# Two 64-wide halves of the TensorE array for the attention and recurrent-head matmuls, and the scores issued inside a weight piece

## The edit

- `scores`: one call per head pair for both heads. Head e's keys and queries lie in the 64 rows e of the array; `kcur` loses its zero half, and the second head's scores go to banks TA and TB (`TAB`). The call moves from steps 0 and 1 into the middle of piece 0, after its fourth slice, and waits there for `vn_ready` and for `o_ln` of the head before.
- `attend`: one call in step 4; each head writes its own 64 output rows, from 64 stationary columns.
- Levels: each chunk of 64 by itself, 64 stationary columns and 32 moving ones, on alternating column halves; DVE masks 128 columns in place of 256 and adds in two halves of the partitions.
- State times query: two matmuls of 64 stationary columns in place of one of 128.
- DVE: `soften(0)` moves behind `finish` and the reciprocal of step 0, `soften(1)` ahead of `normalise(0)` in step 1. `turn_probs(0)` waits for the second head's scores to have been read.

The semaphore counts follow (`E["scores"]`, `E["pv"]` and `E["pv_out"]` now count head pairs); those hunks and the renamed `keep` tile are left out below.

```diff
@@ -151,12 +151,12 @@
              ("vec_rows", [P, 4, P], F32), ("partial", [P, 3, T], F32), ("mods_low", [P, 4, 2, T], F32)],
             [("kvT", [P, 4, T], F32), ("v_nat", [P, TT, 4 * CHUNK], F32)],
             [("o_raw", [P, 2 * HEADS, T], F32),
-             ("kcur", [P, 2, T], F32), ("vcur", [P, TT, P], F32), ("prob", [P, 2, TT, 256], F32),
-             ("probT", [P, 2, TT, P], F32), ("qa", [P, T], F32), ("iraw", [P, T], F32), ("qh", [P, T], F32),
+             ("kcur", [P, T], F32), ("vcur", [P, TT, P], F32), ("prob", [P, 2, TT, 256], F32),
+             ("probT", [P, 2, 2, TT, P], F32), ("qa", [P, T], F32), ("iraw", [P, T], F32), ("qh", [P, T], F32),
              ("zf", [P, T], F32), ("gh", [P, T], F32), ("key", [P, T], F32), ("cum", [P, T], F32),
              ("ex", [P, T], F32), ("rx", [P, T], F32), ("vn", [P, TT, P], F32), ("kdn", [P, TT, P], F32),
              ("dif", [P, 2, T], F32), ("eb", [P, T], F32), ("qb", [P, T], F32), ("S", [P, T], F32),
-             ("state", [P, NCH, P], F32), ("xlev", [P, 2, T], F32), ("keep", [P, T], F32),
+             ("state", [P, NCH, P], F32), ("xlev", [P, 2, T], F32),
              ("lev_mask", [P, 6, CHUNK], F32), ("dist", [P, 192], F32), ("band", [P, 192], F32),
              ("bias_t", [P, 192], F32)],
             [("o_lo", [P, 2 * HEADS, T], F32R), ("o_hi", [P, 2 * HEADS, T], F32R), ("merged", [P, KT, T], F32)],
@@ -273,7 +274,8 @@
         A = [ps(f"acc_bank{i}", [P, T]) for i in range(3)]
         SC = ps("two_banks", [P, 2 * T])
         SC0, SC1 = SC[:, 0:T], SC[:, T:2 * T]
-        TA, TB, PB = ps("bank_ta", [P, T]), ps("bank_tb", [P, T]), ps("bank_pb", [P, T])
+        TAB, PB = ps("bank_tab", [P, 2 * T]), ps("bank_pb", [P, T])
+        TA, TB = TAB[:, 0:T], TAB[:, T:2 * T]
         KV_BANKS = [A[0], A[1], A[2], PB]
         OUT_BANKS = [[A[0][:], A[1][:], A[2][:], PB[:]], [SC0, SC1, TA[:], TB[:]]]
         TURN_BANKS = [TA[:], TB[:]]
@@ -627,11 +629,13 @@
                 w_h, w_l = w_pair(g, looped)
                 return piece(w_h, kt), piece(w_l, kt)
 
-            def block_piece(g, it, gp, o, mov_hi, mov_lo, k0, first, last, operand=None):
+            def block_piece(g, it, gp, o, mov_hi, mov_lo, k0, first, last, operand=None, between=None):
 
                 pe.wait_ge(lo_ready, g + 1 + it * gp)
                 wh, wl = weights(g, 8, gp)
                 for k in range(8):
+                    if between is not None and k == 4:
+                        between()
                     if operand is not None:
                         pe.wait_ge(operand, k0 + k + 1)
                     mm = three(o, (wh[:, k, :], wl[:, k, :]), (mov_hi[:, k0 + k, :], mov_lo[:, k0 + k, :]),
@@ -741,33 +745,27 @@
                     for i in range(TT):
                         t = pe.transpose(TA[:, i * P:(i + 1) * P], iraw[:, i * P:(i + 1) * P], ident[:])
                     t.then_inc(E["vT_done"], 1)
-                    scores(0, v)
                 elif step == 1:
-                    pe.wait_ge(E["s_taken"], both(v, 0))
-                    scores(1, v)
+                    pass
                 elif step == 2:
                     if first:
                         pe.wait_ge(E["q_ready"], 1)
                     turn_probs(0, v)
                 elif step == 3:
-                    attend(0, v)
                     turn_probs(1, v)
                 elif step == 4:
-                    attend(1, v)
-                    pe.wait_ge(E["pT_own"], both(v, 1))
+                    attend(v)
                     pe.wait_ge(E["kd_ready"], v)
                     for i in range(TT):
                         t = pe.transpose(TA[:, i * P:(i + 1) * P], dif[:, 0, i * P:(i + 1) * P], ident[:])
                     t.then_inc(E["kdT_done"], 1)
                 elif step == 5:
                     pe.wait_ge(E["kdn_ready"], v)
-                    pe.wait_ge(E["s_taken"], both(v, 1))
                     for ch in range(NCH):
                         lo = CHUNK * (ch % 2)
                         t = pe.matmul(chunk_sum(ch), kdn[lo:lo + CHUNK, ch // 2, :],
                                       vn[lo:lo + CHUNK, ch // 2, :], start=True, stop=True)
                     t.then_inc(E["U_done"], 1)
-                    pe.wait_ge(E["pT_prev"], both(v, 1))
                     for i in range(TT):
                         t = pe.matmul(TB[:, i * P:(i + 1) * P], key[:, i * P:(i + 1) * P], qh[:, i * P:(i + 1) * P],
                                       start=True, stop=True)
@@ -785,40 +783,45 @@
                             pe.wait_ge(lev_kept, level(v, u - 2, 6))
                         xv = level_view(xlev[:, u % 2, :], m)
                         nb = CHUNK // m
-                        for i in range(TT):
-                            t = pe.matmul(bank[:, i * CHUNK:(i + 1) * CHUNK], xlev[:, u % 2, i * P:(i + 1) * P],
-                                          xv[:, i * nb:(i + 1) * nb, 1, :], start=True, stop=True)
+                        for ch in range(NCH):
+                            i, lo = ch // 2, CHUNK * (ch % 2)
+                            t = pe.matmul(bank[lo:lo + CHUNK, i * 32:(i + 1) * 32], xlev[:, u % 2, ch * CHUNK:(ch + 1) * CHUNK],
+                                          xv[:, ch * nb // 2:(ch + 1) * nb // 2, 1, :], start=True, stop=True)
                         t.then_inc(lev_done, 1)
                 elif step == 9:
                     pe.wait_ge(lev_kept, level(v, 6, 6))
-                    pe.wait_ge(E["pv_out"], both(v, 1))
+                    pe.wait_ge(E["pv_out"], v)
                     for i in range(TT):
                         for ch in (2 * i, 2 * i + 1):
-                            pe.matmul(PB[:, ch * CHUNK:(ch + 1) * CHUNK], state[:, ch, :],
-                                      qb[:, ch * CHUNK:(ch + 1) * CHUNK], start=ch % 2 == 0, stop=False)
+                            for d in (0, CHUNK):
+                                pe.matmul(PB[d:d + CHUNK, ch * CHUNK:(ch + 1) * CHUNK], state[:, ch, d:d + CHUNK],
+                                          qb[:, ch * CHUNK:(ch + 1) * CHUNK], start=ch % 2 == 0, stop=False)
                         t = pe.matmul(PB[:, i * P:(i + 1) * P], vn[:, i, :], S[:, i * P:(i + 1) * P], start=False, stop=True)
                     t.then_inc(E["oT_done"], 1)
                 else:
                     pe.wait_ge(E["sq_ready"], v)
                     pe.matmul(TB[:], ones[:], dif[:, 1, :], start=True, stop=True).then_inc(E["ss_done"], 1)
 
-            def scores(e, v):
+            def scores(v):
+
                 pe.wait_ge(E["qa_ready"], v)
                 pe.wait_ge(E["kcur_landed"], v * 32)
-                if e == 0:
-                    pe.wait_ge(d_order, (v - 1) * ORD)
+                pe.wait_ge(d_order, (v - 1) * ORD)
+                pe.wait_ge(E["vn_ready"], v)
+                pe.wait_ge(E["o_ln"], v - 1)
                 for i in range(TT):
                     k0 = 0 if i == 0 else 64 * (2 * i - 1)
                     width = P if i == 0 else 192
-                    t = pe.matmul(SC[:, i * 256 + 256 - width:(i + 1) * 256], qa[:, i * P:(i + 1) * P],
-                                  kcur[:, e, k0:k0 + width], start=True, stop=True)
+                    for e, bank in enumerate((SC, TAB)):
+                        rows = slice(CHUNK * e, CHUNK * e + CHUNK)
+                        t = pe.matmul(bank[:, i * 256 + 256 - width:(i + 1) * 256], qa[rows, i * P:(i + 1) * P],
+                                      kcur[rows, k0:k0 + width], start=True, stop=True)
                 t.then_inc(E["scores"], 1)
 
             def turn_probs(e, v):
                 pe.wait_ge(E["prob"], both(v, e))
                 if e == 0:
-                    pe.wait_ge(E["r_ready"], v - 1)
-                    pe.wait_ge(E["vn_ready"], v)
+                    pe.wait_ge(E["s_taken"], both(v, 1))
                 else:
                     pe.wait_ge(E["pT_own"], both(v, 0))
                     pe.wait_ge(E["pT_prev"], both(v, 0))
@@ -828,20 +831,17 @@
                     t = pe.transpose(TB[:, (i - 1) * P:i * P], prob[:, e, i, 0:P], ident[:])
                 t.then_inc(E["pT"], 1)
 
-            def attend(e, v):
-                pe.wait_ge(E["pT_own"], both(v, e))
-                pe.wait_ge(E["pT_prev"], both(v, e))
+            def attend(v):
+                pe.wait_ge(E["pT_own"], both(v, 1))
+                pe.wait_ge(E["pT_prev"], both(v, 1))
                 pe.wait_ge(E["vcur_landed"], v * 32)
-                if e == 0:
-                    pe.wait_ge(E["vn_ready"], v)
-                    pe.wait_ge(E["o_ready"], v - 1)
-                else:
-                    pe.wait_ge(E["pv_out"], both(v, 0))
+                pe.wait_ge(E["o_ready"], v - 1)
                 for i in range(TT):
-                    t = pe.matmul(PB[:, i * P:(i + 1) * P], vcur[:, i, :], probT[:, 0, i, :], start=True, stop=i == 0)
-                    if i:
```

(84 more changed lines are left out.)

## The program it belongs to

```python
# SEQ 512, D_MODEL 2048, 16 attention heads of 64 (4 key/value heads), window of 2 chunks + own, CHUNK 64
# 8 recurrent heads (HGRN2) of 128 keys x 128 values
h = rms_norm(x, pre_mix_norm) * (1.0 + sc1) + sh1
q_a, k_a, v_a, f_b, q_b, i_b, g_b, gate_a, gate_b = jnp.split(h @ w_in, split_idx, axis=-1)
# attention, per chunk of 64 queries and band of 128 keys:
s = jnp.einsum('bcqhgd,bckhd->bchgqk', qc, kb) * 64 ** -0.5 - slopes * dist
m = jnp.maximum(s.max(axis=-1), sink)
p = jnp.exp(s - m[..., None])
probs = p / (p.sum(axis=-1) + jnp.exp(sink - m))[..., None]
y_a = jnp.einsum('bchgqk,bckhd->bcqhgd', probs, vb) @ w_branch_a
# recurrent heads, per chunk of 64, all float32:
b = jnp.cumsum(log_f, axis=2)
decay = jnp.exp(where(causal, b[t] - b[s], -inf))
out = einsum('bhts,bhsv->bhtv', einsum('q,k,decay'), v) + einsum(q * exp(b), state)
state = exp(b_last) * state + einsum(k * exp(b_last - b), v)
y_b = (rms_norm(out) * silu(g_b)) @ w_branch_b
x = x + g1 * rms_norm((sigmoid(gate_a) * y_a + sigmoid(gate_b) * y_b) @ w_out, post_mix_norm)
...   # then the feed-forward half with a width-3 convolution
```

## The kernel as it stood

| what | value |
|---|---|
| time, median of 3 | 2816.24 us (2814.35 to 2816.27) |
| profiled execution: its own time, its span | 2817.47 us, 2816.0 us |
| granted clock of TensorE, mean over the span | 0.991 of full speed |
| PE, DVE, ACT busy, whole span | 98%, 67%, 38% |
| PE, DVE, ACT busy, 600 to 700 us (in the head steps) | 100.00, 71.84, 45.53 of 100 us |
| one cast of a piece to its high part (L592, ACT) | 1050 ns, mean of 305 |
| one low part of a piece (L598, DVE) | 1223 ns, mean of 305 |
| starts of the transposes of `iraw` (L742) in two heads one after the other | 616.77 and 690.47 us, so 73.7 us a head |
| PE's `vn` transposes end; ACT copies them | 617.2 us; 621.53 to 622.09 us |

### Its profile

One profiled execution on the slowest core, in us unless ns is written; L12 is line 12 of the kernel. 1 busy time (PEld: TensorE's weight loads), 2 busy tenths in 40 slices (PEclk: granted clock), 3 DMA queues, 4 the chain that ended last, 5 costly groups with the idle time before them and its releaser, 6 DMA issues.

```text
span 2816.0 us, 43641 instructions
## 1 busy us (share of the span) xinstructions
PE 2748.8 (98%) x15886; PEld 2424.7 (86%) x15886; DVE 1882.4 (67%) x2524; ACT 1063.4 (38%) x1428; POOL 101.9 (4%) x189
## 2 busy tenths in 40 slices
PE   5999999999999999999989999999999999999998
PEld 5788888888788888878868999999999998888886
DVE  7857777777765666545567788888888884334334
ACT  4344444444622222232343444444444443223223
POOL 0030000000000000002210000000000000000000
PEclk9999999999999999999989999999999999999999
DMA  9942222222277777726653443434343435523222
GB/s 360 314 120 73 79 77 77 76 82 81 62 216 211 214 214 218 209 97 225 227 162 108 128 131 104 130 104 130 104 130 104 129 91 195 215 97 98 97 97 105
DMA packets 454225, 400.80 MB, mean 142 GB/s; under 512 B 21595, under 2 KB 378226, under 8 KB 451456
## 3 DMA queue, kind: packets, MB, share of 16 engines
q1 hardware_dynamic: 430064, 340.83, 40.7%
q0 software_dynamic: 14176, 54.69, 5.5%
q10 hardware_dynamic: 9904, 4.26, 0.6%
HBM read 378.73 MB, written 20.99 MB: 142 GB/s over the span
## 4 chain that ended last, share of the span: by engine, by line
PE 93%; DVE 3%; DMA 1%; issue 1%; ACT 1%; SPq 0%; DVEq 0%; POOL 0%; ACTq 0%
PE acc_bank L622 19%; PE acc_bank L624 19%; PE acc_bank L623 19%; PE two_banks L622 3%; PE two_banks L624 3%; PE two_banks L623 3%; PE bank_pb L624 2%; PE bank_pb L622 2%; PE bank_pb L623 2%; PE bank_ta L622 2%; PE bank_tb L622 2%; PE bank_tb L624 2%; PE bank_ta L624 2%; PE bank_tb L623 2%; PE bank_ta L623 2%
## 5 line engine op out<-in xcount | busy, mean ns | idle before, releaser
L598 DVE TENSOR_TENSOR w_lo<-raw,w_hi 128x1024 fp32r<-128x1024 f32 x305 | 372.8, 1223 | 677.7 <-ACT w_hi L592 677.6
L592 ACT CAST w_hi<-raw 128x1024 fp32r<-128x1024 f32 x305 | 320.1, 1050 | 898.8 <-PE acc_bank L624 431.6
L622 PE MATMUL acc_bank<-h_hi,w_hi 128*128 128x512 f32 x1268 | 503.2, 397 | 6.5 <-DVE h_lo L1634 6.5
L624 PE MATMUL acc_bank<-h_hi,w_lo 128*128 128x512 f32 x1268 | 494.8, 390 | 0.0
L623 PE MATMUL acc_bank<-h_lo,w_hi 128*128 128x512 f32 x1268 | 494.4, 390 | 0.0
L622 PEld LDWEIGHTS acc_bank<-h_hi,w_hi 128*128 128x128 f32 x1268 | 238.7, 188 | 53.2 <-issue 6.5
L624 PEld LDWEIGHTS acc_bank<-h_hi,w_lo 128*128 128x128 f32 x1268 | 238.4, 188 | 50.6
L623 PEld LDWEIGHTS acc_bank<-h_lo,w_hi 128*128 128x128 f32 x1268 | 238.8, 188 | 47.0
L622 PE MATMUL acc_bank<-h_hi,s_hi 128*128 128x256 f32 x608 | 172.1, 283 | 0.0
L623 PE MATMUL acc_bank<-h_lo,s_hi 128*128 128x256 f32 x608 | 172.1, 283 | 0.0
L624 PE MATMUL acc_bank<-h_hi,s_lo 128*128 128x256 f32 x608 | 172.1, 283 | 0.0
(11 more groups left out here) (527 smaller groups left out, 6660.8 us busy)
## 6 DMA issues: line engine op xcount, KB each, us to landing
raw<-in_w_in_dram SPq DMA_DIRECT2D x148, 512.0 KB, 4.0
raw<-in_w_mod_dram SPq DMA_DIRECT2D x96, 512.0 KB, 4.4
raw<-in_w_ffn_up_dram SPq DMA_DIRECT2D x96, 512.0 KB, 4.4
raw<-in_w_ffn_down_dram SPq DMA_DIRECT2D x86, 512.0 KB, 3.6
raw_odd<-in_w_ffn_up_dram SPq DMA_DIRECT2D x76, 512.0 KB, 4.5
mods_low<-in_w_mod_dram SPq DMA_DIRECT2D x32, 512.0 KB, 9.7
raw<-in_w_out_dram SPq DMA_DIRECT2D x32, 512.0 KB, 4.3
y<-in_w_mod_dram POOLq DMA_DIRECT2D x64, 256.0 KB, 4.3
```

The lines of the kernel that those rows point to most:

```text
L592: act.copy(w_pair(g, gp)[0][:], raw[n % RAW][:]).then_inc(hi_ready, 1)
L598: dve.tensor_tensor(w_l[:], raw[n % RAW][:], w_h[:].bitcast(F32), ALU.subtract).then_inc(lo_ready, 1)
L622: pe.matmul(o, stat[0], mov[0], start=start, stop=False)
L624: return pe.matmul(o, stat[1], mov[0], start=False, stop=stop)
```

## Measured

Run time went up by 1.8%.

The changed kernel takes 2868.32 us (median; 2866.56 to 2870.78) against 2816.26 us in the same session: 1.0183 times as long, 95% interval 1.0169 to 1.0197. That is 52 us more. The spans of the two profiled executions, 2816.0 and 2867.7 us, are 51.7 us apart, so the traces can be compared line by line.

What follows compares the result with a forecast made beforehand. PE was taken as the limit in the head steps, without idle time. 7 x 6.6 + 3 = 49 us, less 8 x 1.2, plus 8 x 1, gave about +48 us; predicted 2862 us, range 2838 to 2896.

Steps and rivals of the forecast that it cites:

- The chain: Head step, reciprocal to first head's turn: softening, exponentials, cast, low part, softening, normalising; turn at 637.2, not 630.6, PE idle 6.6 us.
- the turns: PE's added idle time at the first head's probabilities, all head steps: 7 x 6.6 + 3 = 49 us lost.
- The scores' own wait: Scores wait for the copy of `vn`, about 2 us, hidden in the 6.6 us of idle time.
- The first step: First head step, with no `finish` before it: loses about 3 us.
- The term that was wrong: Half-width work on PE: 8 x 1.2 us saved, 8 x 1 us added; savings and costs about cancel.
- the levels and the state product: Both double their records on PE and cost 0.5 to 2 us more a head.
- switches between array shapes: On PE, summed together with levels and state product as 8 x 1 us more.
- The attention product: The attention's second product on PE, at a 0.07 us pitch: saves 1.2 us a head, 8 x 1.2 in all.

## Looking back

### Why the prediction was right, and where its terms were wrong

The forecast was 2862 us, 46 us more than before, in a range of 2838 to 2896; measured were 2868.3 us, 52 more. Its terms added up to +48; the 2 us between that and +46 were given no reason.

**The main cause.** The new order of the work, not the halves of the array, makes the kernel slower. "The turn" below is the place where TensorE transposes the first head's probabilities, ahead of piece 2. Before, it came 13.8 us behind the transposes of `iraw` in each head step; now it comes 20.4 to 20.5 us behind them (17.5 in the first step, 20.2 in the last), and TensorE waits. With the old order of scores and softening put back and the halves kept, the kernel took 2808.5 us against 2817.0 before and 2868.3 changed: the halves save about 8 us and the order costs about 60.

**The chain.** The forecast said that VectorE's softening of the first scores, now behind the reciprocal, drags the exponentials, the cast and low part of piece 2, the second softening and the normalising behind it, and it put the turn at 20.4 us. In the traced step it is 20.43 us. The durations were those of the trace before, laid end to end in the new order of each engine's own program. This term stands on its own: 49 us were forecast for the turns, and 3.7 + 6 x 6.66 + 6.35 = 50.0 us were measured.

**The scores' own wait is hidden.** The forecast counted the wait in the middle of piece 0, about 2 us, as lying inside the longer one. With the scores early and VectorE's new order kept, that wait was gone, the wait at the turn grew from about 3.6 to 5.9 us, and the time was 2867.0 us, that of the changed kernel. But late scores are not harmless: with VectorE's softening put back in front and the scores left late the time was 2861.1 us, because the softening, and with it the reciprocal, then waits for them. The forecast named only the softening's place; the late scores are a second cause, each sufficient by itself.

**The first step** has no `finish` of a head before it. It was put at 3 us and measured 3.7 (the turn 17.5 against 13.8 us behind the transposes).

**The term that was wrong: the halves.** The forecast had the levels and the state product, which double their records, cost 0.5 to 2 us more, and put them into the sum as +1 us a head step together with the switches between array shapes. That went by a pitch of 0.07 us for halves, read from the chunk sums. The levels' records of 64 stationary and 32 moving columns on alternating column halves came 0.033 us apart, so a pair of levels fell from 1.70 to 1.05 us; counted with the edges of the group (from the last piece matmul before it to the second behind it, less two pitches), from 1.80 to 1.25 us, three times a head step. The state product went from 2.67 to 3.20 us by the same count. Together they save 1.1 us a head step. The attention product was forecast at 1.2 us saved; it went from two groups of 1.56 us to one of 1.68 us, which with its edges is 1.3 us. So behind the turn the halves save 2.4 us a head step by groups where the sum had 0.2. By the whole stretch from the turn to the next `iraw` transposes, with the old order put back, it is 2.3 us (57.6 us against 59.9). In the last head step they save nothing: there TensorE waited 3.1 us for VectorE in the levels, where it had waited 1.0, and from the turn to the last small matmul it took 1.1 us more than before (58.1 against 57.0 us).

**The term that was missing: the clock.** Behind the idle stretch at the turn TensorE was granted the 1.2 GHz level for some 3 to 5 us. In one step the seven records of the turn took 1.37 us in place of 0.68 and the next matmuls came 0.43 us apart in place of 0.23, 1.6 us in all; in the step before it the low clock lasted longer, and it was 2.7 us. Head steps of 79.7 and 80.9 us alternate for this. Over the eight steps it is 17.8 us (counted from the turn to the twelfth matmul behind it, which was 3.30 us before). With TensorE kept busy by fourteen matmuls that compute nothing of use ahead of the turn, in all head steps but the first, the head steps came down to 78.1 us (all but one, in which 2.08 us of rest were left and the clock fell) and the kernel to 2855.8 us, 12.5 us less at the same moment of the turn; by the same count the low clock then cost 3.5 us. The low clock behind the first, hidden wait costs nothing, by the kernel with early scores.

**The sum again.** Turns: 50.0 us. Halves behind the turn: 7 x 2.3 - 1.1 = 15.0 us less. Low clock: 17.8 us more. That gives 52.8 us, and at the end of the head steps the traces are 52.8 us apart; the spans differ by 51.7, since 1.1 us came back behind them, which no run explains. That the forecast came within 6 us was luck in two of its terms: the halves saved 15.0 us where it had 1.6, and the low clock, which it did not count, cost 17.8. These two errors nearly cancelled.

**The switch between array shapes.** The Trainium skill's page "TensorEngine Tiling (Array Packing)", section "Key Properties", says that switching the tiling mode drains the engine. The traces fit that, and put the price low: between the last piece matmul and a half-width group it is 0.31 us (649.70 to 650.01 us with the old order put back) where two piece matmuls are 0.23 us apart. In the state product, which switches between half and full width eight times, the doubled records cost nothing: eight of half width took 0.38 us and four of full width 0.39. Its 0.5 us lie at the switches into half width: a full-width group between them took 0.42 us to the next half-width one in place of 0.28, three times a head step, and the entry from the last piece matmul 0.32 in place of 0.22.

### What to carry to other kernels

When work is moved within an in-order program, write down for each engine what stands behind the moved piece, and follow the chain through all engines to the next point where the bottleneck engine waits; here a reciprocal of 3.35 us ahead of a softening held up a cast on ScalarE, the low part that waits for it on VectorE, and in the end TensorE. To run two small matmul groups at once is only worth what the groups take (here the scores' two groups of 1.06 us became one of 1.40 us); if the pairing needs a bank that comes free late, put back the order first and measure the halves alone. An idle stretch of the matmul engine can be dearer than its length: count the low clock behind it (here 1.6 to 2.9 us each time), but only where nothing longer hides it.

### What the runs showed of the hardware that was not expected

- Matmuls of plain float32 with 64 stationary columns on alternating column halves start 0.033 us apart with 32 moving columns (32 records in 1.05 us), and 0.060 us apart with 128 moving columns (28 records in 1.68 us); full-width ones with 64 moving columns 0.105 us. With the same 64 moving columns, in the state product, it was 0.048 us at half width and 0.098 us at full width, so twice the records took the same time.
- Scores on 64 rows whose group uses one row half only took 1.40 us for eight records against 1.06 us on all 128 rows. Paired on both row halves, all sixteen took 1.40 us (177.95 to 179.35), the two of a pair starting 0.01 us apart there, and 0.01 to 0.04 us in other head steps.
- An idle stretch of 2.06 us, ahead of the scores, was already followed by the 1.2 GHz level: PEclk 0.56 in 660 to 662 us. A rest of 2.08 us ahead of the turn was too (PEclk 0.60 in 430 to 432 us, with the fourteen matmuls added), while rests of 0.39 us were not. Behind the turn the level was kept for some 3 to 5 us of full work, longer in one head step than in the next.
